# One-hot tiles interleaved by four tokens instead of two

## The diff under test

In the four one-hot tiles the tokens were interleaved by two: a tile of 8 tokens was 4 groups x 128 keys x 2 tokens, so that VectorE's innermost run was two fp16 elements and a token's 128 columns, which TensorE reads both as weights and as moving data, stood 4 bytes apart. Now the tiles are 2 groups x 128 keys x 4 tokens: the innermost run is four elements, and a token's columns stand 8 bytes apart. The constant tile of key numbers, made once at the start, is twice as wide. The count of instructions, their element counts and their types are the same, as are all waits.

```diff
-        iota2 = sb("iota2", [P, KEYS, 2], F16)
+        iota4 = sb("iota4", [P, KEYS, 4], F16)
...
-        hot1 = overlay("hot1", 0, [P, 2, 4, KEYS, 2], F16)
-        hot2 = overlay("hot2", 4, [P, 2, 4, KEYS, 2], F16)
-        hot2h = overlay("hot2h", 8, [P, 2, 4, KEYS, 2], F16)
-        hot2l = overlay("hot2l", 12, [P, 2, 4, KEYS, 2], F16)
+        hot1 = overlay("hot1", 0, [P, 2, 2, KEYS, 4], F16)
+        hot2 = overlay("hot2", 4, [P, 2, 2, KEYS, 4], F16)
+        hot2h = overlay("hot2h", 8, [P, 2, 2, KEYS, 4], F16)
+        hot2l = overlay("hot2l", 12, [P, 2, 2, KEYS, 4], F16)
...
-            pre.link(nc.vector.tensor_copy(iota2[:], iota.unsqueeze(2).broadcast_to([P, KEYS, 2])))
+            pre.link(nc.vector.tensor_copy(iota4[:], iota.unsqueeze(2).broadcast_to([P, KEYS, 4])))
...
                         def spread(x):
-                            return x[:, bass.ds(64 * b + 8 * q, 8)].rearrange("p (n t) -> p n t", t=2).unsqueeze(
-                                2).broadcast_to([P, 4, KEYS, 2])
-                        keys2 = iota2[:].unsqueeze(1).broadcast_to([P, 4, KEYS, 2])
-                        nc.vector.tensor_tensor(hot1[:, slot], keys2, spread(idx16[:, 0, :]), ALU.is_equal)
-                        nc.vector.tensor_tensor(hot2[:, slot], keys2, spread(idx16[:, 1, :]),
+                            return x[:, bass.ds(64 * b + 8 * q, 8)].rearrange("p (n t) -> p n t", t=4).unsqueeze(
+                                2).broadcast_to([P, 2, KEYS, 4])
+                        keys4 = iota4[:].unsqueeze(1).broadcast_to([P, 2, KEYS, 4])
+                        nc.vector.tensor_tensor(hot1[:, slot], keys4, spread(idx16[:, 0, :]), ALU.is_equal)
+                        nc.vector.tensor_tensor(hot2[:, slot], keys4, spread(idx16[:, 1, :]),
                                                 ALU.is_equal).then_inc(hot2_done.sem, 1)
                         dve.wait_ge(hot2_done.sem, hot2_done.at(l, 8 * b + (q + 1)))
                         nc.vector.tensor_tensor(hot2h[:, slot], hot2[:, slot], spread(wth), ALU.mult)
...
                         for t in range(4):
                             dst = bank[4 + q % 4][:, t * P:(t + 1) * P]
-                            at = (slice(None), q // 2 % 2, 2 * (q % 2) + t // 2, slice(None), t % 2)
+                            at = (slice(None), q // 2 % 2, q % 2, slice(None), t)
                             nc.tensor.matmul(dst, hot1[at], hot2h[at], start=True, stop=False)
                             ins = nc.tensor.matmul(dst, hot1[at], hot2l[at], start=False, stop=True)
                         ins.then_inc(gated.sem, 1)
```

## The computation

```python
s1 = jnp.einsum('thd,hkd->thk', q[:, :, 0], sub_keys[:, 0])
s2 = jnp.einsum('thd,hkd->thk', q[:, :, 1], sub_keys[:, 1])
v1, i1 = lax.top_k(s1, 16)
v2, i2 = lax.top_k(s2, 16)
cand = (v1[..., :, None] + v2[..., None, :]).reshape(..., 256)
cidx = (i1[..., :, None] * 128 + i2[..., None, :]).reshape(..., 256)
sv, pos = lax.top_k(cand, 16)
eidx = jnp.take_along_axis(cidx, pos, axis=-1)
gate = jax.nn.softmax(sv, axis=-1)
act = jax.nn.gelu(jnp.einsum('thkd,td->thk', u_tab[eidx], xc), approximate=False)
return jnp.einsum('thk,thkd->td', gate * act, v_tab[eidx])
```

## Where the time went without the edit

| | us |
|---|---|
| time, median of 3 runs | 4126.68 |
| lowest and highest run | 4126.25 and 4130.93 |
| the profiled execution's own time | 4126.25 |
| its span in the profile | 4124.5 |
| TensorE (PE) busy | 3904.5 (95%) |
| VectorE (DVE) busy | 2749.1 (67%) |
| GpSimd (POOL) busy | 2520.9 (61%) |
| ScalarE (ACT) busy | 765.5 (19%) |

### Profiler output for the unedited kernel

One profiled execution on the slowest core, in us unless ns is written; L12 is line 12 of the kernel. 1 busy time (PEld: TensorE's weight loads), 2 busy tenths in 40 slices (PEclk: granted clock), 3 DMA queues, 4 the chain that ended last, 5 costly groups with the idle time before them and its releaser, 6 DMA issues.

```text
span 4124.5 us, 54153 instructions
## 1 busy us (share of the span) xinstructions
PE 3904.5 (95%) x19024; PEld 3139.2 (76%) x19024; DVE 2749.1 (67%) x3951; ACT 765.5 (19%) x1307; POOL 2520.9 (61%) x1268
## 2 busy tenths in 40 slices
PE   7999996889999999999989999788899999999998
PEld 6778875667777888888877798666677778888886
DVE  7435998886999444444584459988869984444445
ACT  1541112331111110110015411133311111101101
POOL 5435573446777666666653455744477776676674
PEclk9999998999999999999999999999999999999999
DMA  3112234666544333333221123356665443333331
GB/s 139 52 62 92 89 145 133 197 195 232 193 177 171 120 120 115 121 117 117 91 85 60 62 93 110 123 158 197 194 236 190 177 153 123 122 112 122 122 112 71
DMA packets 224634, 546.56 MB, mean 133 GB/s; under 512 B 9728, under 2 KB 141056, under 8 KB 174976
## 3 DMA queue, kind: packets, MB, share of 16 engines
q1 hardware_dynamic: 46656, 335.57, 22.5%
q10 hardware_dynamic: 177856, 209.36, 15.3%
HBM read 442.12 MB, written 102.76 MB: 132 GB/s over the span
## 4 chain that ended last, share of the span: by engine, by line
PE 75%; DVE 18%; issue 5%; POOL 1%; ACT 0%; DVEq 0%; DMA 0%; ACTq 0%; SPq 0%; POOLq 0%
PE bank L1082 23%; PE bank L1083 23%; PE bank L1084 23%; DVE ki L903 2%; PE bank L1205 1%; PE bank L1400 1%; DVE pick L946 1%; DVE kv__78 L900 1%; DVE hot L984 1%; DVE pos L903 1%; DVE pick L943 1%; PE bank L1401 1%; DVE sv L900 1%; DVE route L949 1%; DVE ks L908 1%
## 5 line engine op out<-in xcount | busy, mean ns | idle before, releaser
L377 POOL TENSOR_SCALAR part_h<-landing 128x1024 fp32r<-128x1024 f32 x632 | 820.1, 1298 | 1516.3 <-PE bank L1084 801.2
L380 POOL TENSOR_TENSOR part_l<-landing,part_h 128x1024 fp32r<-128x1024 f32 x632 | 1711.0, 2707 | 52.7
L1082 PE MATMUL bank<-XTh,part_h 128*128 128x512 f32 (+1 forms) x2688 | 1075.5, 400 | 11.0 <-DVE XTl L709 7.7
L1084 PE MATMUL bank<-XTh,part_l 128*128 128x512 f32 (+1 forms) x2688 | 1044.8, 389 | 0.0
L1083 PE MATMUL bank<-XTl,part_h 128*128 128x512 f32 (+1 forms) x2688 | 1041.1, 387 | 0.0
L1083 PE MATMUL bank<-part_l,Wh 128*128 128x512 f32 x2048 | 813.6, 397 | 0.0
L1082 PE MATMUL bank<-part_h,Wh 128*128 128x512 f32 x2048 | 810.8, 396 | 2.1 <-DVE Wl L1015 1.3
L1084 PE MATMUL bank<-part_h,Wl 128*128 128x512 f32 x2048 | 806.0, 394 | 0.0
L1082 PEld LDWEIGHTS bank<-XTh,part_h 128*128 128x128 f32 x2688 | 510.6, 190 | 114.6 <-issue 11.9
L1084 PEld LDWEIGHTS bank<-XTh,part_l 128*128 128x128 f32 x2688 | 510.3, 190 | 106.5
L1083 PEld LDWEIGHTS bank<-XTl,part_h 128*128 128x128 f32 x2688 | 511.8, 190 | 90.3 <-issue 0.5
(11 more groups left out here) (165 smaller groups left out, 3563.9 us busy)
## 6 DMA issues: line engine op xcount, KB each, us to landing
landing<-stream SPq DMA_DIRECT2D x316, 1024.0 KB, 4.8
dense_gates<-spill ACTq DMA_DIRECT2D x32, 2048.0 KB, 9.1
gate<-dense_gates ACTq DMA_DIRECT2D x64, 1024.0 KB, 4.8
early_acts<-early ACTq DMA_DIRECT2D x128, 256.0 KB, 2.3
acts_in<-early_acts ACTq DMA_DIRECT2D x32, 1024.0 KB, 7.4
LNP<-ln ACTq DMA_DIRECT2D x5, 1024.0 KB, 4.9
X<-x SPq DMA_DIRECT2D x4, 512.0 KB, 9.5
keyT<-keys ACTq DMA_DIRECT2D x2, 1024.0 KB, 4.8
```

Of the source, the lines that this page charges most:

```text
L377: nc.gpsimd.tensor_scalar(part_h[k][:, w], landing[s][:, w], 1.0, 0.0, ALU.mult, ALU.add).then_inc(high_part, 1)
L380: nc.gpsimd.tensor_tensor(part_l[k][:, w], landing[s][:, w], part_h[k][:, w].bitcast(F32), ALU.subtract).then_inc(split.sem, 1)
L1082: nc.tensor.matmul(dst, sth, mvh, start=first, stop=False)
L1084: return nc.tensor.matmul(dst, stl, mvh, start=False, stop=last)
```

## Expected

TensorE was taken to set the pace in building the dense gates. 0 us on TensorE, 0 on VectorE and under 0.3 us at the start gave 4126.5 us, range 4112 to 4145 us.

## On the chip

The edit cost 0.84% of the run time.

The kernel became slower: 4164.11 us (4162.98 to 4165.3, 4 runs) against 4127.9 us (4126.25 to 4130.93, 4 runs), a ratio of 1.0084 (95% interval 1.0070 to 1.0097), or 36.2 us. The profiled execution of the changed kernel has a span of 4160.9 us, 36.4 us more than that of the kernel before.

A forecast was written before the change was run, and what follows sets the result against it.

The forecast's parts named there:

- That a step of 8 bytes between columns is as free as one of 4: On TensorE in the dense-gate building: operand columns 8 bytes apart instead of 4 add 0 us, though no row shows it.
- The strongest rival: TensorE reads at half pace with 8-byte step: 2048 matmuls take 58 ns more each, 119 us, about 4245 us; slower: 0.20.
- That the same hold-ups would stay: In the dense-gate building, VectorE's hold-ups behind GpSimd's split stay the same; TensorE's last-product waits were 34, 78 us in all.
- That VectorE gains nothing from a run of four: VectorE's one-hot instructions again take 684 ns, since the inner run of two costs nothing visible: 0 us.
- How VectorE is held up: A VectorE instruction normally taking 0.68 us took 2.55 us while GpSimd's 2.73 us subtraction of L380 ran, making TensorE wait.

## Afterwards

### Why the prediction was wrong

The main cause: here TensorE took a moving operand whose fp16 columns stood 8 bytes apart at half the pace of one whose columns stood 4 bytes apart. The starts of the 128-column matmuls went from 58 to 118 ns apart. With only the moving operands interleaved by four, they were 117 ns apart and the kernel took 4163.15 us; with only the weights interleaved by four, 60 ns and 4133.44 us, against 4130.13 us of the kernel before on the same chip.

- **That a step of 8 bytes between columns is as free as one of 4: the step that failed.** The prediction saw that no row showed a step of 8 bytes, took it for free all the same, and put 0 us for it in the sum. By the traces it cost 0.42 us for each of 256 quads (four tokens, eight of these matmuls), 107 us, of which 36.2 us reached the kernel's time. The Trainium skill, page "SBUF — State Buffer", section "Door 1: The DMA port swizzle (why `[64,N]` ≈ `[32,N]`)", describes lines of 16 bytes and lets bf16 data step by up to 8 elements for free. Here a step of 4 fp16 elements, which still puts two columns in each 16 bytes, made the moving read take 118 instead of 58 ns: the measurement decides.
- **The strongest rival had the mechanism and not the net.** This was the way to a slower kernel that the prediction named and held for less likely: a read at half pace. At 119 us its gross price was near the 107 us of the traces; but it let all of it reach the end, at 4245 us, while the kernel took 4164.11 us.
- **That the same hold-ups would stay: wrong, and the reason for the small net.** VectorE, which makes the one-hot tiles in two slots used in turn, is held up at times while GpSimd splits the streamed tables, and with two slots it can't run far enough ahead to hide it. With TensorE needing 0.42 us more per quad, VectorE had time to spare: its own waits for TensorE in front of a tile rose from 71.2 to 132.3 us. The hold-ups got shorter too, with 32 instead of 64 one-hot instructions over 2 us; no run tells how much each of the two gave. TensorE's waits for the tiles went from 34 of 2.3 us on average to 31 of 0.8 us, 54 us less. And with waits of at most 0.8 us, where they had reached 2.4 us, the granted clock in the stage stayed at 1.00 instead of 0.96, an estimated 22 us. Together that leaves 31 of the 107 us; the 5 us up to the measured 36.2 are not placed. With four slots in both kernels, so that VectorE may run further ahead, the one interleaved by two took 4062.93 us and the one interleaved by four 4134.24 us: 71.3 us apart, since most of these waits were then gone from both.
- **That VectorE gains nothing from a run of four: right.** The median of the instruction that makes `hot2` was 684 ns before and after, about as long as 512 fp32 elements take (677 ns).
- **How VectorE is held up: right.** A VectorE instruction of 0.69 us took 2.55 us beside GpSimd's subtraction before; after the change one took 2.68 us, as below. In both traces every one-hot instruction over 2 us ended 0.54 to 0.55 us after such a subtraction did. The Trainium skill, page "SBUF — State Buffer", section "SBUF: two separate sides", says that a VectorE instruction with two SBUF inputs and a GpSimd instruction that reads SBUF lock each other out of a shared pair of ports; the trace agrees, with VectorE's 2.68 us ending at 699.19 us, 0.54 us after GpSimd's end.

The timeline of the changed kernel, start and duration in us:

```profile
695.94 2.71 POOL L380 TENSOR_TENSOR part_l<-landing,part_h 128x1024 fp32r<-128x1024 f32 x1
696.51 2.68 DVE L987 TENSOR_TENSOR hot2h<-hot,wth 128x1024 f16<-128x1024 f16 x1
```

It stays open why columns 8 bytes apart were read at half pace; still wider steps were not tried. That the clock fell because of the waits is read from timelines and from six kernels (0.96 in the two where the waits reached 2.3 to 2.4 us, 0.98 to 0.99 in the one where 15 of up to 2.0 us were left, 1.00 in the three where they were at most 0.8 us or absent); no run changed the clock alone.

### What to carry to other kernels

A layout shared by two engines has to be priced on both: VectorE's inner run of two fp16 elements was already enough here (684 ns with two and with four), and every element more in it widens the step at which TensorE reads its columns. Where no row shows an access pattern's pace, that pace is the uncertain term and belongs in the range. And when an engine that is now and then starved gets slower, look first at its waits and at its clock, for they give back part of the price: 107 us gross came to 36 us here, and to 71 us with four slots in both kernels, where most of the waits were gone.

### What the runs showed of the hardware

- Moving fp16 columns 8 bytes apart: 118 ns per 128-column matmul; 4 bytes apart: 58 ns, both at the 2.4 GHz level.
- The weight load's record grew too with a step of 8 bytes, from 97 to 113 ns, but loads that overlap hid it: 60 instead of 58 ns per matmul, and no time that the runs can tell (1.0007, 0.9997 to 1.0017).
- A wait of 2.43 us on TensorE was followed, 0.8 us after its end, by fp32 matmuls 0.43 instead of 0.23 us apart. All 13 drops of the clock in the two stretches of the kernel before began within 1.4 us of the end of a wait of 2.2 to 2.4 us.
- The VectorE instructions that took over 2 us, 64 before and 32 after, all ended 0.54 to 0.55 us after a GpSimd subtraction of some 2.7 us beside which they ran.
